# A tenth far slot for the experts' weights, and another order at the end of the mixers

**Profiler page.** The page is one execution under the profiler, slowest core; times in us unless marked ns, Lnnn a source line. Parts: engine busy times, 40 slices in busy tenths (PEclk is TensorE's granted clock), DMA queues, the critical chain, the costliest instruction groups (busy, mean ns, idle before and its releaser), DMA issues.

```text
span 1966.1 us, 30669 instructions
## 1 busy us (share of the span) xinstructions
PE 1755.0 (89%) x13446; PEld 1308.0 (67%) x13446; DVE 850.7 (43%) x1324; ACT 659.7 (34%) x988; POOL 107.2 (5%) x102
## 2 busy tenths in 40 slices
PE   7999999999999999999999879968778888969595
PEld 6998999999989999997587543423324544424141
DVE  4689566554688566553676330100103542101011
ACT  5775445445685445531342220000001341000001
POOL 6100000005000000000001000000000000000000
PEclk9999999999999999999999989979889898989797
DMA  6444456546343455546142089999999139999997
GB/s 224 129 151 135 146 161 184 193 159 214 119 161 129 139 163 180 193 150 207 65 169 100 14 365 426 424 426 424 426 420 380 63 143 380 426 424 426 426 424 292
DMA packets 149742, 480.80 MB, mean 245 GB/s; under 512 B 6369, under 2 KB 117288, under 8 KB 125993
## 3 DMA queue, kind: packets, MB, share of 16 engines
q1 hardware_dynamic: 148329, 476.28, 63.5%
q0 software_dynamic: 864, 1.45, 0.5%
q10 hardware_dynamic: 416, 1.11, 0.2%
HBM read 477.77 MB, written 1.05 MB: 244 GB/s over the span
## 4 chain that ended last, share of the span: by engine, by line
PE 72%; DVE 10%; DMA 10%; SPq 3%; ACT 3%; issue 2%; POOL 0%; DVEq 0%; ACTq 0%
PE psum L1507 14%; PE psum L573 12%; PE psum L574 12%; PE psum L575 11%; DMA more_ring<-in_exp_w_down 9%; PE psum L1290 3%; PE psum L1532 3%; SPq L164 3%; PE psum L1094 2%; DVE ring_lo L2324 2%; PE psum L1478 2%; PE psum L1556 1%; PE psum L1061 1%; PE psum L1205 1%; PE psum L1175 1%
## 5 line engine op out<-in xcount | busy, mean ns | idle before, releaser
L2324 DVE TENSOR_TENSOR ring_lo<-ring,w_hi 128x1024 fp32r<-128x1024 f32 (+1 forms) x236 | 277.0, 1187 | 215.2 <-ACT w_hi L1685 214.7
L1685 ACT ACTIVATE w_hi<-ring 128x1024 fp32r<-128x1024 f32 (+3 forms) x268 | 263.3, 1001 | 286.2 <-PE psum L575 243.6
L1507 PE MATMUL psum<-more_ring,xT 128*32 128x256 f32 x2016 | 235.5, 511 | 1.0 <-DMA more_ring<-in_exp_w_up 1.0
L573 PE MATMUL psum<-xT_hi,w_hi 128*128 128x256 f32 x736 | 213.1, 289 | 8.7 <-DVE xT_lo L2366 7.0
L574 PE MATMUL psum<-xT_lo,w_hi 128*128 128x256 f32 x736 | 209.4, 284 | 0.0
L575 PE MATMUL psum<-xT_hi,ring_lo 128*128 128x256 f32 x736 | 209.2, 284 | 0.0
L1507 PEld LDWEIGHTS psum<-more_ring,xT 128*32 128x32 f32 x2016 | 100.0, 117 | 123.6 <-issue 106.9
L1532 PE MATMUL psum<-more_ring,low 128*32 128x512 f32 x624 | 111.2, 736 | 57.0 <-DMA more_ring<-in_exp_w_down 55.7
L573 PEld LDWEIGHTS psum<-xT_hi,w_hi 128*128 128x128 f32 x736 | 142.3, 193 | 14.7 <-issue 6.8
L573 PE MATMUL psum<-x_hi,w_hi 128*128 128x256 f32 x512 | 144.2, 282 | 0.0
L573 PE MATMUL psum<-hid_hi,w_hi 128*128 128x256 f32 x512 | 143.7, 281 | 0.0
(11 more groups left out here) (460 smaller groups left out, 3155.3 us busy)
## 6 DMA issues: line engine op xcount, KB each, us to landing
more_ring<-in_exp_w_down SPq DMA_DIRECT2D x44, 1536.0 KB, 36.9
more_ring<-in_exp_w_gate SPq DMA_DIRECT2D x42, 1536.0 KB, 29.4
more_ring<-in_exp_w_up SPq DMA_DIRECT2D x42, 1536.0 KB, 29.6
ring<-in_w_in SPq DMA_DIRECT2D x26, 1536.0 KB, 6.7
ring<-in_exp_w_gate SPq DMA_DIRECT2D x22, 1536.0 KB, 30.0
ring<-in_exp_w_up SPq DMA_DIRECT2D x22, 1536.0 KB, 34.9
ring<-in_w_up SPq DMA_DIRECT2D x20, 1536.0 KB, 7.0
ring<-in_w_down SPq DMA_DIRECT2D x16, 1536.0 KB, 6.7
```

Of the source, the lines that this page charges most:

```text
L573: pe.matmul(o, w[0], x[0], start=start, stop=False, skip_group_check=shared)
L1507: last = pe.matmul(o[32 * j:32 * j + 32, b, 0:256], k.xgT[:, r0 + r, 32 * e:32 * e + 32], u[:, r, j:E_FF:3], start=r0 + r == 0, stop=r0 + ...
L1685: a.activation(hi, u, ACT.Copy).then_inc(*k.whi.up(n))
L2324: eng.tensor_tensor(lo, u, hi.bitcast(F32), ALU.subtract).then_inc(*k.wlo(n).up(n))
```

**Old kernel.**

| what | value |
|---|---|
| median of 3 runs | 1970.94 us (1970.82 to 1971.76) |
| profiled execution: its time, its span | 1967.68 us, 1966.1 us |
| PE busy | 1755.0 us, 89% of the span |
| DVE, ACT, POOL busy | 850.7, 659.7, 107.2 us |
| GB/s in the slices of the experts' stages that are full | 420 to 426 |
| chain that ended last: PE, DVE, DMA, SP's queue | 72%, 10%, 10%, 3% |
| of it: DMA more_ring<-in_exp_w_down | 9% |

**Computes.**

```python
# first block, end of a layer's mixer
mixed = sigmoid(g_sb) * (sb @ w_sb) + sigmoid(g_dsa) * (dsa @ w_dsa) + sigmoid(g_hg) * (hg @ w_hg)
x = x + mixed @ w_out
# second block, end of a layer; 32 rows for each of 16 experts
hid = silu(xg @ w_gate[e]) * (xg @ w_up[e])
y = (hid @ w_down[e]) * g
```

**Change tried.** Three things. (1) `more` gets ten slots instead of nine. Room for it comes from `low`: the ring now begins behind the 2816 elements of each partition that the experts use of it, `ey` is put over the routing's tiles there, and `final_gain` goes where the memory's keys were. The new slot, number 4 of the whole ring, covers `idft`; in the first experts' stage it is loaded after the last use of `idft`, and in the order of loads it stands behind the ring's four. (2) hgrn's projection is made before dsa's, so that dsa's is the one taken by quarters at the end; the weights are loaded in the same order. DVE's products with hgrn's result stand ahead of the splits of panel o3. (3) ACT makes the last gate before the high parts of o3 instead of after them.

```diff
-MORE = 9
+MORE = 10
...
+        low_at = r.at
         self.low = r.take("low", [P, NU + 4, T])
...
-        r = Room(nc, second)
+        r = Room(nc, low_at + 4 * (4 * T + 1792))
...
-        self.final_gain = self.low[:, 18:22, :].rearrange("p a b -> p (a b)")
+        self.final_gain = Room(nc, mk_at).take("final_gain", [P, D])[:, :]
...
-        self.ey = low[:, at + 1024:at + 2048].rearrange("p (a b) -> p a b", a=2)
-        self.ehidT = low[:, at + 2048:at + 2816].rearrange("p (a b c) -> p a b c", a=4, b=2)
+        self.ey = low[:, 0:1024].rearrange("p (a b) -> p a b", a=2)
+        self.ehidT = low[:, at + 1024:at + 1792].rearrange("p (a b c) -> p a b c", a=4, b=2)
...
     # pe_mixers
+    pe.wait_ge(*ps.act("hgT", l).at("hgT", l))
+    pe_branch(k, l, 2, 2, k.hg_oT, 0)
+    pe_branch(k, l, 2, 2, k.hg_oT, 1)
     pe.wait_ge(*ps.dve("dv", l, 1).at("dv", l, 1))
     pe_branch(k, l, 1, 3, k.dsa_oT, 0)
     pe_branch(k, l, 1, 3, k.dsa_oT, 1)
-    pe.wait_ge(*ps.act("hgT", l).at("hgT", l))
-    pe_branch(k, l, 2, 2, k.hg_oT, 0)
-    pe_branch(k, l, 2, 2, k.hg_oT, 1)
...
     # act_mixers
-    act_gate(k, l, 8)
+    act_gate(k, l, 8, 2)
+    act_refill(k, l, "g8", 0)
+    act_refill(k, l, "g8", 1)
...
     # dve_mixers
     low("o0", 0, 1, 2)
+    dve_branch(k, l, 2, 0)
+    dve_branch(k, l, 2, 1)
     low("o3", 0, 1)
-    dve_branch(k, l, 1, 0)
-    dve_branch(k, l, 1, 1)
     dve_branch_end(k, l)
...
     # sp_layer
+    branch(2, "w_br_hgrn", 2)
     branch(1, "w_br_dsa", 3)
-    branch(2, "w_br_hgrn", 2)
...
     # sp_experts
-    ring.order = list(range(SLOTS, CLEAR[i])) + ring.order + list(range(CLEAR[i], SLOTS + MORE))
+    ring.order = list(range(SLOTS + 1, CLEAR[i])) + ring.order + [SLOTS] + list(range(CLEAR[i], SLOTS + MORE))
     units = expert_units(k, i)[early:]
-    for unit in units[:-4]:
+    for n, unit in enumerate(units[:-4]):
+        if i == 0 and n == SLOTS + MORE - early - 1:
+            sp.wait_ge(*k.ps.dve("invT", 1).at("invT", 1))
         ring.load(sp, *unit, runs=True)
...
-CLEAR = (SLOTS + 6, SLOTS + 3)
+CLEAR = (SLOTS + 7, SLOTS + 4)
```

More of the change, by code:

```diff
@@ L408, in memory @@
         r = Room(nc, base)
+        mk_at = r.at
         mk1, mv1 = r.take("mkT1", [P, 2, T]), r.take("mv1", [P, NT, N_MEM * HD])
@@ L417, in memory @@
         self.mainT = r.take("mainT", [P, ND, T])
+        self.st = r.take("st", [P, 64])
+        low_at = r.at
         self.low = r.take("low", [P, NU + 4, T])
-        self.st = r.take("st", [P, 64])
         self.q_factor = self.st[:, 62:62 + NT]
@@ L746, in pe_branch @@
                              start=r == 0, stop=r == nrow - 1)
-        if b == 2 and q % 2 and f < ND - 1:
+        if b == 1 and q % 2 and f < ND - 1:
             last.then_inc(*k.br_part.up(l, f // 2))
@@ L750, in pe_branch @@
         last.then_inc(*k.ring.used.up("br", l, b))
-    elif b < 2:
+    elif b != 1:
         last.then_inc(*ps.full("br", l, b, half).up("br", l, b, half))
@@ L2366, in low @@
         v.tensor_tensor(k.xT_lo[:, at, :], k.mixT[:, at, :], k.xT_hi[:, at, :].bitcast(F32), ALU.subtract).then_inc(*k.xlo.up("out", l, s))
-    v.wait_ge(*ps.act("g8", l).at("g8", l))
+    v.wait_ge(*ps.act("g5", l).at("g5", l))
     for s in range(4):
@@ L2371, in dve_branch_end @@
         at = slice(2 * s, 2 * s + 2)
-        v.wait_ge(*(k.br_part.at(l, s) if s < 3 else k.ring.used.at("br", l, 2)))
-        g = k.gate[:, 2 * ND + 2 * s:2 * ND + 2 * s + 2, :]
-        i = v.tensor_tensor(g, tiles(ps.of("br", l, 2, h))[:, 2 * b:2 * b + 2, :], g, ALU.mult)
+        v.wait_ge(*(k.br_part.at(l, s) if s < 3 else k.ring.used.at("br", l, 1)))
+        g = k.gate[:, ND + 2 * s:ND + 2 * s + 2, :]
+        i = v.tensor_tensor(g, tiles(ps.of("br", l, 1, h))[:, 2 * b:2 * b + 2, :], g, ALU.mult)
         if b:
-            i.then_inc(*ps.dve("br", l, 2, h).up("br", l, 2, h))
-            v.wait_ge(*ps.dve("br", l, 2, h).at("br", l, 2, h))
+            i.then_inc(*ps.dve("br", l, 1, h).up("br", l, 1, h))
+            v.wait_ge(*ps.dve("br", l, 1, h).at("br", l, 1, h))
         else:
@@ L3304, in pool_mix @@
     g = k.nc.gpsimd
-    g.wait_ge(*k.ps.dve("br", l, 1, f).at("br", l, 1, f))
-    g.tensor_tensor(k.mixT[:, 4 * f:4 * f + 4, :], k.gate[:, 4 * f:4 * f + 4, :], k.gate[:, ND + 4 * f:ND + 4 * f + 4, :], ALU.add).then_inc(*k.mix_pool.up(l, f))
+    g.wait_ge(*k.ps.dve("br", l, 2, f).at("br", l, 2, f))
+    g.tensor_tensor(k.mixT[:, 4 * f:4 * f + 4, :], k.gate[:, 4 * f:4 * f + 4, :], k.gate[:, 2 * ND + 4 * f:2 * ND + 4 * f + 4, :], ALU.add).then_inc(*k.mix_pool.up(l, f))
 def pool_vectors(k, l):
```

**Predicted.** It took DVE's order to bound both mixer ends and transfers to bound the experts' stages: 1970.9 - 8 (mixers) - 7.4 (experts) = 1955.5 us, range 1950 to 1963.

**Effect.** Run time went down by 0.81%.

The change takes 1954.51 us (median of 4 runs, 1951.96 to 1957.24) against 1971.35 us before, measured beside it: a ratio of 0.9919, with a 95% interval of 0.9904 to 0.9935, that is 16.8 us (some 13 to 19). The profiled execution took 1955.03 us; before it was 1967.68 us, so the two traces differ by only 12.65 us, and what they show has to be taken by stages.

What follows compares the result with a forecast made beforehand.

Steps and rivals of the forecast that it cites:

- A slot is worth one unit of transfer in each experts' stage: Experts' stages: a tenth far slot fills the nearly empty queue before the first slots come free; 3.7 us each, 7.4 together.
- Hgrn first, and products ahead of the splits: Mixer ends: both hgrn products and POOL's first sum precede o3's splits, dsa's quarters taken as they come; together 8 us.
- the splits of o3 were to end when they did before: Second mixer's end: DVE's last splits of the output weights still end at 680.8, with hgrn's products ahead of them.
- 690.3: Second mixer's end: only dsa's last quarter follows TensorE's end at 687.6, so the end comes at 690.3 instead of 693.2.
- the 4 us a layer: Each mixer's end: estimated gain of 4 us, less where POOL's second sum holds up DVE's splits.
- has done the first three quarters by then: Second mixer's end: when the last quarter ends at 690.3, TensorE has already done the first three quarters.
- What spoke against it: Stalling qkv loads and held-back DVE splits at the mixers' ends, both together: 1974.6 us; slower overall had chance 0.02.
- a stall of up to 11.1 us: Three of four qkv panels take slots the last down units hold; their loads might stall TensorE by 3 x 3.7 us.
- The other fear: Mixer ends: POOL's sums hold back DVE's splits so that the 8 us gained there are lost.

**Why the prediction was right.**

The forecast was 1955.5 us, 15.4 us faster; the kernel takes 1954.5 us, 16.8 us faster than the runs beside it. The main cause is two waits that got shorter, independent of each other. In the experts' stages, 6.6 us shorter in the traces, the transfers had stood nearly still just before the first slot came free. At the ends of the mixers, 7.0 us shorter, VectorE's program had held work behind a transfer that it didn't need.

**A slot is worth one unit of transfer in each experts' stage: right.** The forecast was 1.57 MB at 425 GB/s, 3.7 us, twice. The stage is bound by what is still to be loaded when the first slot comes free. From its first expert matmul to its last landing it took 315.4 and 315.2 us before, 312.0 and 311.9 after: 3.3 on average, 6.6 together for 7.4. With the slot alone it was 311.5 in both stages, 3.8 us less; with all of the change but the tenth slot 315.3 and 315.0. The slot alone made the kernel 5.4 us faster (3.4 to 7.9).

**Hgrn first, and products ahead of the splits: right in its course, 7.0 us for 8 in the traces.** The step was that both products and POOL's first sum would lie ahead of the splits of panel o3, and that dsa's quarters would then be taken up as they come. From the last dsa product to the squares of the next norm, the two layers' mixer ends took 61.84 and 60.54 us before, 57.71 and 57.71 after: 4.1 and 2.8 us less. Three readings of the forecast were off.

First, the splits of o3 were to end when they did before, at 680.8 on the clock of the old trace. They ended 2.4 us later (at 677.43 in the trace after, in which the same point of the program comes 5.8 us earlier), since POOL's second sum ran beside them: 4.57 us for the two, and 2.36 us in a kernel whose splits ran with no sum beside them. Most of it was caught up, as VectorE had no wait left and takes 1.9 us for a quarter where TensorE takes 2.5: on the old clock the last low part ended at 691.2, where 690.3 was forecast. This is what the Trainium skill, page "SBUF — State Buffer", section "Who interferes with whom", leads one to look for: a DVE instruction with two SBUF inputs and a GpSimd instruction that reads SBUF exclude each other for a whole instruction, and the one issued second waits. The trace agrees: POOL's second sum is issued 0.16 us behind a split and takes 3.32 us instead of 2.41; of the splits, the longest takes 3.44 us instead of 1.22:

```profile
L2329 DVE TENSOR_TENSOR ring_lo<-ring,w_hi x6: 1215/1222/3435, 665.4 to 687.6; 128x1024 fp32r<-128x1024 f32 x6
```

Second, the forecast set that 690.3, the end of the last quarter, against 693.2 before. But 693.2 is where the third quarter's low part ended; the last ended at 694.0 (the view takes the last two low parts together, before and after):

```profile
692.54 1.47 DVE L2366 TENSOR_TENSOR xT_lo<-x,xT_hi 128x512 fp32r<-128x512 f32 x2
683.93 1.47 DVE L2371 TENSOR_TENSOR xT_lo<-x,xT_hi 128x512 fp32r<-128x512 f32 x2
```

Like for like the forecast was 3.7 us, and 2.8 came. Third, the rest of the 4 us a layer seems to have been counted for TensorE, which "has done the first three quarters by then". It had done them by then before as well: from the end of the last low part to the end of the first piece that needed it went 1.0 us in both kernels (694.0 to 695.0 before, 685.4 to 686.4 after).

In the first layer the gain came out at 4.1 us all the same, but by luck, with a term that the forecast hadn't: before, TensorE had run at half its clock right behind the wait, after being busy for 2.6 of the 6 us from 246 to 252 us; in the trace after, busy for 5.0 of those 6, it did not. The windows of before and after (PEclk is the third number from the end):

```profile
252.00:254.00 2.00, 2.00 (x9) 2.00 (x10) 0.69 (x1) 0.00 (x1) 0.00 (x0) 0.50 0.50 188
```

```profile
252.00:254.00 2.00, 2.00 (x19) 2.00 (x18) 1.23 (x1) 0.19 (x1) 0.00 (x0) 1.00 0.42 157
```

**Hgrn first is not enough: the gate's place and the splits' place count.** With the last gate alone put back behind the high parts of o3, the kernel took 1967.84 us and the mixers' ends were 2.3 and 4.0 us longer than before the change: VectorE waited 5.73 us for that gate, and everything behind it in its program waited too. With only the splits of o3 put back ahead of hgrn's products it took 1962.14 us, and the mixers' ends were 60.4 and 60.5 us, so most of the gain was gone.

**What spoke against it came in small part.** Three of the four qkv panels do take slots that the last down units hold, and the last of their loads is issued later, 6.4 us behind the stage's last landing instead of 4.1: the fear was a stall of up to 11.1 us. In the trace after, the 128 matmuls on these panels take 34.77 us of the chain, as before, and in the 50 us behind the last landing TensorE waits for no transfer of theirs. The other fear, that POOL's sums hold back VectorE's splits, did come, at 2.4 us, of which 0.9 were left at the end of the mixer.

**What is not settled.** By the stages the change is worth 7.0 + 6.6 = 13.6 us; the medians say 16.8 (13 to 19). The mixers' order by itself, with nine slots, gave 10.5 us (8.3 to 13.0) in the medians and 7.1 in its trace's mixer ends, and no run shows where the other 3.4 lie. Part of this goes with TensorE's clock. Averaged over an execution, the granted clock was 0.948 to 0.954 of full speed in 19 executions of the kernel before, 0.952 to 0.957 in five with nine slots, and 0.953 to 0.957 in four of the change. Among those with 0.953 the kernel before took 1968.7 to 1969.1 us, nine slots 1961.2 and 1961.8, and the change 1957.2: differences of 7 and, by a single execution, 12 us. Whether the change raises the clock, by its shorter waits, or the executions differed by chance (see the last section) is not shown. So the total came within 1.0 us of the forecast although both of its terms came out smaller in the traces, which is in part luck.

**What to carry to other kernels.**

Where a stage is bound by transfers, look for the slices in which the queue stands still ahead of the first freed buffer: they show that there was time to load more. One more buffer was worth 3.1 to 3.9 us a stage here, about one unit's transfer time; what another would be worth no run shows. In an engine that runs one fixed program, ask of each operation in front of a late one what it waits for: a gate whose matmuls had been done for 9 us, put behind two copies that waited for a transfer, undid a reordering of three engines. And price work that moves to another place in the program with what runs beside it there, not with its time where it stood.

**What the runs showed of the hardware.**

TensorE's granted clock differed between executions where nothing in the kernel did. From the squares at the second layer's start (chain, line 613, 468.05 us before) to the transposes of dsa's last weights (line 838, 652.63 us before), the stretch took 184.6 us before, at a mean granted clock of 0.99, and 187.6 us with the slot alone, at 0.97, whose program is the same there; with the change it took 183.2 us at 1.00, and with nine slots 186.2 at 0.99, again the same program. TensorE's busy time grew by 2.6 and 1.3 us of these two differences of 3.0; where the rest went is not shown. Between the two experts' stages, from the last landing to the next first expert matmul, it took 152.2 us before and 156.8 after, at mean granted clocks of 0.91 and 0.87; among the windows of 4 us in the middle of it, the granted clock was below 0.9 in five running from 1532 to 1552 us after, most at half (1.2 of 2.4 GHz), and in three running from 1548 to 1560 us before. The four other kernels, all with the change's order of the experts' loads, took 152.2 to 153.4 us there, so that order is not what made it longer. Two profiled executions can so differ by 3 to 5 us in one such stretch, in either direction, and an effect of 3 us is read from its own stage, not from the span.
